# GpSimd out of a barrier, copies of u beside the output projection, and conv weights as ready blocks in a hybrid SSD and conformer decoder block

### What does this kernel compute?

```python
h = rmsnorm(x, norm_mix_g); proj = h @ w_in            # 1024 -> 4624
z, xbc, dt_raw, glu = split(proj)
xbc = silu(causal_depthwise_conv(xbc, w4)); y = ssd_chunked(...)   # chunks of 128
y = rmsnorm((y + D * xh) * silu(z))
a, g = split(glu)
u = a * sigmoid(g)
u = causal_depthwise_conv(u, cf_conv_w, cf_conv_b)     # 31 taps, 1024 channels
u = silu(layernorm(u, cf_ln_g, cf_ln_b))               # over the channels
x = x + concatenate([y, u]) @ w_out
x = x + cross_attention(rmsnorm(x), rmsnorm(mem))      # 4 heads, 256 memory tokens
x = x + (silu(hf @ w_gate) * (hf @ w_up)) @ w_down     # hf = rmsnorm(x), hidden 2816
return rmsnorm(x)
```

### Which lines change?

The barrier at the end of the conformer part no longer counts GpSimd. The taps' blocks are built on the host as float32 and loaded in two DMAs; the factor 0.5 of the GLU moves from the taps to the scale that follows the convolution. The shifted copies of u on DVE are spread anew: three batches of 8 in the GLU stage and five in the output stage, where there were six and two. In the drain of the SSD part three GLU groups move to the middle of steps 30 to 32 on all engines, and the halo of tile 0 moves to the end of step 32; `y_rstd` comes ahead of `y_copy`, and `su_high` ahead of `y_norm`. The LayerNorm sums follow one convolution later. Four key copies come together ahead of the last tile's SiLU.

```diff
-    GLU_AT = {29: (0,), 30: (1, 2), 31: (3, 4, "halo"), 32: (5, 6, 7)}
+    GLU_MID = {30: (1,), 31: (3,), 32: (5,)}
+    GLU_AT = {29: (0,), 30: (2,), 31: (4,), 32: (6, 7, "halo")}
...
@@ pe_ssd, after y_diag(g - 1)
+            for c in GLU_MID.get(g, ()):
+                pe_glu(pe, 0, c)
...
@@ pe_cf
-            pe.wait_ge(*s_diag.at(c))
+            pe.wait_ge(*l_diag[c // 4].at())
...
-                if c:
-                    sums(m, c - 1)
+                if c >= 2:
+                    sums(m, c - 2)
+            sums(m, 6)
             sums(m, 7)
...
@@ act_ssd
+            if 4 <= t < 8:
+                z_silu(t, st, 1)
+            if own(g - 1):
+                y_rstd(g - 1)
             if own(g - 2):
                 y_copy(g - 2)
-            if 4 <= t < 8:
-                z_silu(t, st, 1)
             if own(g):
                 state_copy(g)
-            if own(g - 1):
-                y_rstd(g - 1)
+            for c in GLU_MID.get(g, ()):
+                act_tanh(act, 0, c)
...
@@ conv_bias
-            ... bias=fv[:, c, 0:1], scale=1.0)
+            ... bias=fv[:, c, 0:1], scale=0.5)
...
@@ act_cf
-                else:
-                    act.wait_ge(*s_kmm.at(c))
-                    act.activation(out=KT[:, c, :], ...)
+                elif c == 0:
+                    for k in range(4):
+                        k_copy(k)
+                elif c < 5:
+                    k_copy(c + 3)
                 ln_silu(m, c)
...
@@ dve_ssd, ahead of scores(g)
+            for c in GLU_MID.get(g, ()):
+                dve_glu(dve, 0, c)
+            if own(g + 1):
+                su_high(g + 1, 0)
             if own(g - 1):
                 y_norm(g - 1)
-            if own(g + 1):
-                su_high(g + 1, 0)
...
@@ dve_cf
-                if m < 3 and c >= 2:
-                    dve_copies(dve, m + 1, (c - 2) // 2 if c < 6 else 2, (0, 1) if c % 2 == 0 else (2, 3))
+                if m < 3 and c in (3, 5, 7):
+                    dve_copies(dve, m + 1, c // 6, (2, 3) if c == 5 else (0, 1))
             for oc in range(8):
+                if m < 3 and oc < 5:
+                    dve_copies(dve, m + 1, 1 + (oc + 1) // 2, (0, 1) if oc % 2 else (2, 3))
                 out(m, oc)
-                if m < 3 and 1 <= oc < 3:
-                    dve_copies(dve, m + 1, 3, (0, 1) if oc == 1 else (2, 3))
...
@@ pool_ssd, at the end of glu_weights (make_diag and its calls go)
+            pool.wait_ge(*s_ymm.at(27))
+            for q in range(2):
+                pool.dma_start(out=RB[:, q * 4096:(q + 1) * 4096], in_=diag_d[:, q * 4096:(q + 1) * 4096]).then_inc(*l_diag[q].dma())
...
@@ part_end
-        if e.name != "sp":
+        if e.name in ("pe", "dve", "act") or (n == 1 and e.name == "pool"):
             e.drain().then_inc(*ph.inc(n, e.name))
-        e.wait_ge(ph.sem, 4 * n)
+        e.wait_ge(ph.sem, 4 if n == 1 else 7)
```

More of the change, by code:

```diff
@@ L164, in build @@
     cb_d = din("cb", [128, 12])
-    fw_d = din("fw", [128, 8, 8, 4])
-    ident4_d = din("ident4", [128, 32], BF16)
+    diag_d = din("diag", [128, 8192])
     fv_d = din("fv", [128, 8, 3])
@@ L209, in build @@
     cb = alloc(top, "cb", [128, 12], F32)
-    fw = alloc(top, "fw", [128, 8, 8, 4], F32)
-    ident4 = alloc(top, "ident4", [128, 32], BF16)
     fv = alloc(top, "fv", [128, 8, 3], F32)
@@ L416, in build @@
     t_xp = sig_ring("xp_stored", 4)
-    s_fwh = sig("taps_halved")
-    s_diag = sig("diag_made")
+    l_diag = sig_ring("diag_loaded", 2)
     t_us = t_hT + sig_ring("us_stored", 2)
@@ L1125, in conv_bias @@
                 act.wait_ge(*s_t1.at(m - 2, 7, 1))
-            act.activation(out=cv[m % 2][:, c, :], in_=pb(4 + c % 2), func=AF.Identity, bias=fv[:, c, 0:1], scale=1.0).then_inc(*s_cv.inc(m, c))
+            act.activation(out=cv[m % 2][:, c, :], in_=pb(4 + c % 2), func=AF.Identity, bias=fv[:, c, 0:1], scale=0.5).then_inc(*s_cv.inc(m, c))
         def ln_rstd(m):
@@ L1138, in ln_silu, with k_copy @@
             act.activation(out=unT[:, c, :], in_=t1[c % 2][:], func=AF.Silu, scale=fv[:, c, 1:2], bias=fv[:, c, 2:3]).then_inc(*s_un.inc(m, c))
+        def k_copy(c):
+            act.wait_ge(*s_kmm.at(c))
+            act.activation(out=KT[:, c, :], in_=pb(gl.at("k", c))[:, 0:MEM], func=AF.Copy).then_inc(*s_KT.inc(c))
         def v_copy(mc, hf):
@@ L1160, in act_cf @@
                     act_tanh(act, m + 1, c)
-                else:
-                    act.wait_ge(*s_kmm.at(c))
-                    act.activation(out=KT[:, c, :], in_=pb(gl.at("k", c))[:, 0:MEM], func=AF.Copy).then_inc(*s_KT.inc(c))
+                elif c == 0:
[3 more added lines that the diff above has]
+                    k_copy(c + 3)
                 ln_silu(m, c)
@@ L1263, in dve_ssd @@
         dve.tensor_tensor(out=diagD[:], in0=bc(ident[:].unsqueeze(1), [128, 8, 128]), in1=bc(dcol[:].unsqueeze(2), [128, 8, 128]), op=ALU.mult).then_inc(*s_diagD.inc())
-        dve.tensor_scalar(out=fw[:], in0=fw[:], scalar1=0.5, scalar2=None, op0=ALU.mult).then_inc(*s_fwh.inc())
         dve.wait_ge(*s_nAe.at())
@@ L1628, in su_low @@
             pool.tensor_tensor(out=SUlo[r][:], in0=bc(su_bf[:].unsqueeze(1), [128, 8, 128]), in1=bc(dAl[mt % 2][:, st, r * 8:(r + 1) * 8].unsqueeze(2), [128, 8, 128]), op=ALU.mult).then_inc(*s_SUl.inc(g, r))
[L1630 to L1635, removed]
         def glu_weights():
@@ L1657, in pool_ssd @@
                 glu_weights()
-            if 29 <= g < 33:
-                make_diag(2 * (g - 29))
-                make_diag(2 * (g - 29) + 1)
     def pool_cf(pool):
@@ L1715, in sp_ssd @@
         sp.dma_start(out=dcol[:], in_=dcol_d).then_inc(*s_const.dma(6))
-        sp.dma_start(out=fw[:], in_=fw_d).then_inc(*s_const.dma(7))
         sp.dma_start(out=fv[:], in_=fv_d).then_inc(*s_const.dma(8))
-        sp.dma_start(out=ident4[:], in_=ident4_d).then_inc(*s_const.dma(10))
         sp.dma_start(out=gain1[:], in_=gbc_d).then_inc(*s_const.dma(9))
@@ L1738, in sp_ssd @@
                 sp_load_h(sp, 1)
-            for c in GLU_AT.get(g, ()):
+            for c in GLU_MID.get(g, ()) + GLU_AT.get(g, ()):
                 if c != "halo":
@@ L1840, in build @@
     s_seq = {k: i for i, k in enumerate(s_list)}
-    u_list = [(0, c) for g in sorted(GLU_AT) for c in GLU_AT[g]] + [(m, c) for m in range(1, 4) for c in range(8)]
+    u_list = [(0, c) for g in sorted(GLU_AT) for c in GLU_MID.get(g, ()) + GLU_AT[g]] + [(m, c) for m in range(1, 4) for c in range(8)]
     u_seq = {k: i for i, k in enumerate(u_list)}
@@ L1938, in make_inputs @@
     taps = np.concatenate([np.zeros((1, D), f), np.asarray(inp["cf_conv_w"][0], f)]).reshape(8, 4, 8, 4, 32)
-    fw = taps.transpose(1, 4, 2, 0, 3).reshape(128, 8, 8, 4)
+    fw = taps.transpose(1, 4, 2, 0, 3)
+    diag = np.zeros((4, 32, 8, 8, 4, 32), f)
+    for i in range(32):
+        diag[:, i, :, :, :, i] = fw[:, i]
     fv = np.stack([np.asarray(inp[n][0], f).reshape(8, 128).T for n in ("cf_conv_b", "cf_ln_g", "cf_ln_b")], axis=2)
     ident = np.eye(128, dtype=f).astype(ml_dtypes.bfloat16)
-    ident4 = np.tile(np.eye(32, dtype=f), (4, 1)).astype(ml_dtypes.bfloat16)
     j = np.arange(128)
@@ L1952, in make_inputs @@
         "gbc": np.ascontiguousarray(gbc), "gcol": np.ascontiguousarray(gcol), "dcol": np.ascontiguousarray(dcol), "small": small,
-        "cw": np.ascontiguousarray(cw), "cb": np.ascontiguousarray(cb), "fw": np.ascontiguousarray(fw),
-        "fv": np.ascontiguousarray(fv), "ident": ident, "ident4": ident4, "cst": np.ascontiguousarray(cst),
+        "cw": np.ascontiguousarray(cw), "cb": np.ascontiguousarray(cb), "diag": diag.reshape(128, 8192),
+        "fv": np.ascontiguousarray(fv), "ident": ident, "cst": np.ascontiguousarray(cst),
     }
```

### What does the profiler show before the change?

The page is one execution under the profiler, slowest core; times in us unless marked ns, Lnnn a source line. Parts: engine busy times, 40 slices in busy tenths (PEclk is TensorE's granted clock), DMA queues, the critical chain, the costliest instruction groups (busy, mean ns, idle before and its releaser), DMA issues.

```text
span 1708.6 us, 23933 instructions; the slowest of 8 cores (1679.0 to 1708.6 us)
## 1 busy us (share of the span) xinstructions
PE 1451.6 (85%) x8390; PEld 671.7 (39%) x8390; DVE 861.3 (50%) x1217; ACT 597.9 (35%) x951; POOL 253.5 (15%) x175
## 2 busy tenths in 40 slices
PE   2887898989875577999987894998999999999984
PEld 0343444555543323333332331443444444444431
DVE  4155537878778518356281321454443333344446
ACT  1554555766764323231321322444311111111143
POOL 1352435253246110000000000000000000000000
PEclk8998999999986889787788996999999999999986
DMA  9512211110019284402147437000403132121013
GB/s 180 141 50 59 85 44 50 38 62 38 13 52 133 75 182 56 147 3 72 53 95 164 99 49 172 1 1 1 74 11 64 24 51 37 19 38 20 1 50 148
DMA packets 84644, 113.32 MB, mean 66 GB/s; under 512 B 7856, under 2 KB 55088, under 8 KB 82992
## 3 DMA queue, kind: packets, MB, share of 16 engines
q0 software_dynamic: 46528, 39.36, 16.7%
q1 hardware_dynamic: 38000, 72.43, 13.3%
HBM read 125.43 MB, written 25.69 MB: 88 GB/s over the span
## 4 chain that ended last, share of the span: by engine, by line
PE 64%; DVE 13%; issue 8%; ACT 7%; DMA 4%; POOLq 1%; SPq 1%; DVEq 0%; POOL 0%; ACTq 0%
PE PS L71 63%; ACT L77 2%; DVE sb_RA L89 2%; DVE sb_R L86 2%; DMA xr_s<-sb_xp 2%; DVE sb_Sst L80 1%; DVE sb_t L80 1%; DVE sb_RX L80 1%; POOLq L98 1%; DMA sb_RA<-xT_prev 1%; DVE sb_RA L86 1%; SPq L95 1%; ACT sb_RB L77 1%; ACT sb_R L77 1%; PE PS L74 1%
## 5 line engine op out<-in xcount | busy, mean ns | idle before, releaser
L71 PE MATMUL PS<-sb_R 128*128 128x512 bf16 (+2 forms) x2096 | 446.2, 366 | 41.2 <-DVE sb_R L86 17.8
L71 PEld LDWEIGHTS PS<-sb_R 128*128 128x128 bf16 x2096 | 187.8, 101 | 272.5 <-issue 106.1
L77 ACT ACTIVATE sb_sg<-PS 128x512 bf16<-128x512 f32 x88 | 52.6, 598 | 367.2 <-PE PS L71 364.1
L80 DVE TENSOR_TENSOR sb_aT<-PS,sb_sg 128x512 bf16<-128x512 f32 x88 | 60.8, 692 | 236.7 <-PE PS L71 230.5
L71 PE MATMUL PS<-sb_aT,sb_R 128*128 128x512 bf16 x704 | 163.7, 390 | 14.2 <-DVE sb_R L80 7.1
L71 PE MATMUL PS<-sb_RA 128*128 128x512 bf16 x592 | 147.2, 385 | 21.3 <-ACT sb_xbcT L77 8.7
L71 PE MATMUL PS<-sb_R,sb_Wob 128*128 128x512 bf16 x512 | 131.3, 416 | 18.6 <-ACT sb_R L77 16.1
L71 PEld LDWEIGHTS PS<-sb_aT,sb_R 128*128 128x128 bf16 x704 | 70.3, 100 | 102.2 <-issue 28.1
L71 PE MATMUL PS<-sb_R,sb_RA 128*128 128x512 bf16 x480 | 106.6, 381 | 0.0
L77 ACT ACT_TABLE_LOAD x69 | 88.5, 1283 | 43.0 <-DMA sb_flag<-flag 21.5
L80 POOL TENSOR_TENSOR sb_xw<-sb_xdt,sb_ex 128x1024 bf16<-128x1024 bf16 x31 | 65.3, 2106 | 199.9 <-DVE sb_xdt L80 199.9
(11 more groups left out here) (156 smaller groups left out, 1828.2 us busy)
## 6 DMA issues: line engine op xcount, KB each, us to landing
sb_RA<-xT_own SPq DMA_DIRECT2D x10, 1024.0 KB, 6.8
sb_RA<-xT_prev SPq DMA_DIRECT2D x8, 1024.0 KB, 6.0
sb_xp<-xT_own SPq DMA_DIRECT2D x24, 256.0 KB, 3.2
xr_s<-sb_xp SPq DMA_DIRECT2D x24, 256.0 KB, 2.3
hT_s<-sb_R SPq DMA_DIRECT2D x5, 1024.0 KB, 9.2
yT_s<-sb_ynT SPq DMA_DIRECT2D x16, 256.0 KB, 2.1
sb_R<-hT_s SPq DMA_DIRECT2D x4, 1024.0 KB, 9.9
sb_R<-w_in POOLq DMA_DIRECT2D x8, 512.0 KB, 24.0
```

Source lines behind the costliest of these rows:

```text
L71: return Quiet() if self.e is None else self.e.matmul(out=out, lhsT=lhsT, rhs=rhs, start=start, stop=stop)
L77: return Quiet() if self.e is None else self.e.activation(**kw)
L80: return Quiet() if self.e is None else self.e.tensor_tensor(**kw)
```

### What were the times without the change?

| what | value |
|---|---|
| runs | 1844.23, 1705.5, 1693.88 us; median 1705.5 |
| the profiled execution | 1711.02 us, span of its slowest core 1708.6 us |
| spans of the cores in it | 1679.0 to 1708.6 us |
| TensorE (PE) busy | 1451.6 us, 85% of the span |
| VectorE (DVE) busy | 861.3 us, 50% |
| ScalarE (ACT) busy | 597.9 us, 35% |
| GpSimd (POOL) busy | 253.5 us, 15% |
| DVE copies of u (L89, `sb_RA<-sb_RA`) | 232, 93.0 us, mean 401 ns |
| share of PE in the chain that ended last | 64% |

### What did the forecast say?

The prediction took TensorE to set the pace in the conformer part, with waits between. Its terms, 23 + 14 + 3 - 6 + 8 + 3 = 45 us saved, gave 1660 us, range 1638 to 1684.

### Did it help?

Change in run time: -4.0%.

The kernel after the change takes 1635.5 us (median of four runs) where the kernel before takes 1707.4 (four runs too). The ratio is 0.960, with a 95% interval of 0.953 to 0.967. One run of each kernel was a slow one (1844.2 and 1729.2 us) and is left out of the ratio. The direction was forecast. The gain, 72 us, is well over the 45 of the prediction, and the median lies 2.5 us under the low end of its range.

A forecast was written before the change was run, and what follows sets the result against it.

The forecast's parts named there:

- The barrier, forecast 23 us: End of the conformer part: nearly all of PE's 25.3 us idle for GpSimd's queue goes, less 2 us; 23 us gained.
- The 2 us held back for late reloads: At the barrier ending the conformer part: 2 us return if reloads of the residual come a little late.
- The copies, forecast 14 us less 6 given back: Gated unit's stages: three fewer batches of u copies on DVE remove 14 us of normed-row waits; 6 us taken back.
- Contention in the output stage of the third tile: Third output stage meets w_kv's load and the residual's stores sooner; one of two grounds for taking back 6 us.
- the clock of 0.8 in busy stages: Busy stages: PE's clock of 0.8 means closing gaps doesn't shorten the matmuls; the other ground for taking back 6 us.
- The sums one convolution later, forecast 3 us: Convolution stages: later LayerNorm sums hide some 3 of the 7.9 us that PE waits for the first squares.
- The blocks from DRAM, forecast no gain: Convolution's blocks: loading them replaces GpSimd work that nobody waited for, so no gain.
- The drain's order, forecast 8 us net: Drain of the scan: mid-step gated units fill PE's state-addition and tanh waits; halo at the end lies open; net 8 us.
- The keys' copies, forecast 3 us: Keys at the last tile: moving the keys' copies forward gains 3 us.
- The strongest way to the other side: 2 MB of blocks delay u transfers and first barrier 25 to 30 us, halo adds 8, DMA contention the rest: about 1710.

### Why the prediction had the direction and too small a size

The change saved 72 us because TensorE (PE) stopped waiting in five places, the largest of them the barrier at the end of the conformer part, where it had stood 25.3 us for GpSimd's queue. Each of these parts was put back by itself, and the costs add up to about the whole: the old barrier 26.3 us, the old spread of the copies 16.1, the old order of the LayerNorm sums 12.5, the convolution's blocks multiplied out by GpSimd 9.2, and the old order of the drain 9.1: 73.2 us, where the whole change is worth 72.5 on the chip against which they are reckoned (1693.6 to 1621.1 us). Each cost is known to some 4 us only, so that the sums agree this closely is in part luck. The forecast was 45 us, and the measured 1635.5 us lies 2.5 us below the range of 1638 to 1684. The two terms that were most too small are the LayerNorm sums and the convolution's blocks.

- **The barrier, forecast 23 us: right, a little low.** Before the change TensorE stood 25.3 us at the end of the conformer part for GpSimd's queue, which had just issued weight DMAs that nobody needs there. With GpSimd back in the barrier alone the kernel takes 1647.4 us instead of 1621.1. The 2 us held back for late reloads weren't needed, and the matmuls behind the long wait ran at the lower clock level (granted clock 0.52 and 0.46 us each for the first eight, against 0.26 for the first four without the wait). The Trainium skill, "TensorE: Matmul & The Clock Gate", section "What's actually happening", says that "the default state is throttled, and activity releases the throttle"; these rows agree.
- **The copies, forecast 14 us less 6 given back: the mechanism was right, the deduction wrong.** VectorE held up the stages of the gated unit (GLU): with the six batches of copies it has 27 us of work in a stage of 31 to 32, and PE waits for its results. With the old copies alone put back the kernel takes 16.1 us more: 10.5 in the three GLU stages and most of the rest in the output stages. The forecast took the 14 us out of the waits for the normed rows alone; with the new copies these fell by 10.5 us, from 22.8 to 12.3, and others, for VectorE's results, by 8.0. Contention in the output stage of the third tile was to give back part of the 6 us. It didn't: the length fell from 41.9 to 40.2 us. The other ground for the 6 us was the clock of 0.8 in busy stages. That clock belonged to the profiled core and its neighbour, which had such a stretch of some 160 us in both kernels; the other six ran the GLU stages of tiles 2 and 3 at 1.00, and there a stage fell from 30.9 to 27.6 us. On the two slower cores the GLU stage of tile 2 did stay at 33.6 us, but the output stages of tiles 0 and 1 fell from 41.9 and 40.2 to 35.3 and 30.6 us (core 4), so nothing was given back there either.
- **The sums one convolution later, forecast 3 us: this step was mis-sized; they are worth 12.5.** I had looked only at the single long wait for the first squares. That wait went in the main for another reason: with the halo at the end of the drain, the last y tile is stored before the first convolution and not after; with the old order of the drain and the late sums it is there again, 4.9 us. What the later sums remove are the waits of the tiles behind, where ScalarE's norm with a table load stands between two convolutions. With the old order put back, the convolution stages of tiles 1 and 2 take 25.0 and 23.3 us instead of 21.0, and that of tile 3 33.9 instead of 29.1 (medians of the cores). In tiles 1 and 2 PE waits 2.9 us instead of 1.4, and in one of the two the next convolution takes 3.56 us instead of 1.91, at the lower clock. The two waits for `sb_RX` in the kernel before, 5.9 us together, showed them, and I left them out.
- **The blocks from DRAM, forecast no gain: this step was wrong; they are worth 9.2 us.** The forecast held that they replace GpSimd work that nobody waited for, and nobody did wait for its products. But with GpSimd's multiplications alone put back the kernel takes 1630.3 us instead of 1621.1. The eight ran beside VectorE's, and two of VectorE's instructions with two inputs in SBUF took 2.4 and 3.3 times as long: the scores 2.92 us instead of 1.21, two of the norm of y 4.69 instead of 1.40, while those that read PSUM kept their 1.21. The Trainium skill, "SBUF — State Buffer", section "Who interferes with whom", states that a VectorE instruction with two SBUF inputs contends with a GpSimd instruction that reads SBUF, and one with a single SBUF input outside the 2-port modes doesn't. The trace agrees in both halves. The trace of before had the sign as well: the scores at 2.92 us while GpSimd was at the blocks.
- **The drain's order, forecast 8 us net: right in size (9.1), in part by luck.** A gated unit in the middle of a step was to fill PE's waits for the state additions and for the tanh. Against the old order they shrank by only 3.7 us (28.2 to 24.5) and 3.5 us (11.0 to 7.5). The new order shortens the drain from 99.1 to 88.1 us and takes 1 to 5 us from the first convolution stage, which the forecast didn't have, but it costs 4.6 us in the steps ahead of the drain. Which of the exchanged instructions costs them (the norm's scale ahead of the copy of y, or VectorE's order) was not tried.
- **The keys' copies, forecast 3 us: 1.6 by the two traces** (14.4 + 38.9 to 7.9 + 43.8 us for the keys and the output stage of the last tile). PE gets through the keys 6.5 us sooner and gives 4.9 of it back in the output stage that follows. This part was not put back by itself.
- **The strongest way to the other side** was that the 2 MB of blocks hold up the u transfers and the first barrier. It didn't come: with the blocks from DRAM the drain is 9 us shorter than with GpSimd's.

### What carries over to other kernels?

An engine that nobody waits for can still cost time through its neighbour: compare the duration of one and the same VectorE instruction with and without GpSimd at work before calling GpSimd's work free. A barrier should count only the engines whose work the next part needs. And inside a busy stage of TensorE a wait of 2.9 us cost 4.6 where the clock fell behind it, so go through all the waits that one more independent matmul group would shorten: here they were worth 12.5 us, where one of them had been counted at 3.

### What did the runs show of the hardware that was not expected?

- The same wait of 2.94 us ahead of two equal convolutions was followed once by 3.56 us and once by 1.91 us for the next 32 matmuls (granted clock of the two stages 0.93 and 1.00).
- On the first chip a granted clock of 0.81 stood in long stretches in pairs of neighbouring cores, and not in all four of a die: in the kernel before on cores 2 and 3 from 530 to 691 us (with short interruptions) and on 4 and 5 from 691 to 852, in the changed one on 4 and 5 from 592 to 752. Each lasts some 160 us. In the next two runs of the changed kernel the cores with the lower mean clock were again neighbours: 6 and 7, then 2, 3, 6 and 7 (0.938 to 0.942, the others 0.952 to 0.957).
- Two VectorE multiplications of 128x512 with float32 inputs in SBUF took 4.69 us beside GpSimd and 1.40 us without; a 128x1024 one that reads PSUM took 1.21 us in both cases.
- GpSimd's queue held the barrier for 20 us after the last of its DMAs had been issued (956.3 us to 976.8 us).
